# Summing the squares of the input chunks on TensorE, tile by tile in PSUM, in a two-layer hybrid decoder

**Profiler page.** One profiled execution on the slowest core, in us unless ns is written; L12 is line 12 of the kernel. 1 busy time (PEld: TensorE's weight loads), 2 busy tenths in 40 slices (PEclk: granted clock), 3 DMA queues, 4 the chain that ended last, 5 costly groups with the idle time before them and its releaser, 6 DMA issues.

```text
span 558.4 us, 8646 instructions; the slowest of 8 cores (548.2 to 558.4 us)
## 1 busy us (share of the span) xinstructions
PE 515.7 (92%) x3083; PEld 491.0 (88%) x3083; DVE 447.8 (80%) x718; ACT 371.4 (67%) x653; POOL 259.6 (46%) x223
## 2 busy tenths in 40 slices
PE   7779998999998999899987899999999998889993
PEld 6469988999997999799977799999999986789992
DVE  3288999989999999999799877697475889469742
ACT  4458889899778878878876345555444757458531
POOL 0056644534753365339877243423134337744531
PEclk9899999999998999899999799999999999999997
DMA  2599471130244000132323237343255522237104
GB/s 103 173 282 101 37 50 29 33 61 17 29 30 51 8 1 1 43 110 79 111 76 113 62 117 235 104 150 107 96 172 175 179 76 76 77 114 234 45 5 76
DMA packets 22226, 50.84 MB, mean 91 GB/s; under 512 B 4136, under 2 KB 12072, under 8 KB 22056
## 3 DMA queue, kind: packets, MB, share of 16 engines
q1 hardware_dynamic: 22184, 50.30, 35.2%
HBM read 48.67 MB, written 1.62 MB: 90 GB/s over the span
## 4 chain that ended last, share of the span: by engine, by line
DVE 35%; PE 32%; issue 12%; POOL 8%; ACT 6%; DMA 3%; SPq 2%; POOLq 0%; ACTq 0%; DVEq 0%
PE psum L1446 30%; DVE conv_out L1064 7%; DVE root_then_scan L1106 6%; DVE operand_a L1030 4%; POOL w_split L590 3%; DMA w_raw<-w_big 3%; DVE w_split L1041 3%; DVE psum L1075 2%; DVE inv_rms L1035 2%; POOL input_then_h L605 2%; SPq L519 2%; DVE psum L1047 2%; DVE decay L1091 2%; DVE input_then_h L1082 1%; POOL conv_lo L612 1%
## 5 line engine op out<-in xcount | busy, mean ns | idle before, releaser
L1446 PE MATMUL psum<-operand_a,w_split 128*128 128x420 f32 (+4 forms) x1392 | 268.5, 347 | 20.0 <-DVE operand_a L1030 8.0
L1446 PEld LDWEIGHTS psum<-operand_a,w_split 128*128 128x128 f32 x1392 | 249.3, 193 | 30.6 <-DVE operand_a L1030 13.0
L1446 PE MATMUL psum<-operand_b_hi,w_split 128*128 128x260 f32 (+2 forms) x576 | 123.7, 304 | 1.1 <-DVE gate_half L1120 0.9
L598 POOL TENSOR_TENSOR square_sum<-square_sum,square 128x420 f32<-128x420 f32 (+3 forms) x55 | 60.5, 1100 | 89.4 <-ACT square L756 88.1
L1446 PEld LDWEIGHTS psum<-operand_b_hi,w_split 128*128 128x128 f32 x576 | 95.6, 188 | 3.2 <-issue 2.7
L1446 PE MATMUL psum<-operand_b_lo,w_split 128*128 128x260 f32 (+2 forms) x288 | 86.8, 301 | 0.0
L1064 DVE SCALAR_TENSOR_TENSOR conv_out<-psum,vec,conv_out 128x416 f32<-128x416 f32 (+1 forms) x120 | 76.7, 639 | 8.4 <-ACT conv_out L788 6.9
L612 POOL TENSOR_TENSOR conv_lo<-conv_out,conv_hi 128x416 fp32r<-128x416 f32 (+1 forms) x40 | 44.1, 1103 | 80.6 <-ACT conv_hi L748 74.7
L1041 DVE TENSOR_TENSOR w_split<-w_raw,w_split 128x1024 fp32r<-128x1024 f32 x53 | 77.8, 1470 | 2.8 <-ACT w_split L742 2.8
L742 ACT ACTIVATE w_split<-w_raw 128x1024 fp32r<-128x1024 f32 x68 | 71.2, 1049 | 8.8 <-DMA w_raw<-w_big 8.6
L1477 PE MATMUL psum<-conv_hi,w_ri 128*128 128x416 f32 (+1 forms) x160 | 50.8, 353 | 5.3 <-DVE input_then_h L1082 3.8
(11 more groups left out here) (167 smaller groups left out, 765.0 us busy)
## 6 DMA issues: line engine op xcount, KB each, us to landing
w_raw<-w_big SPq DMA_DIRECT2D x68, 512.0 KB, 3.8
x_then_resid<-x SPq DMA_DIRECT2D x24, 210.0 KB, 6.3
w_pairs_raw<-w_pairs SPq DMA_DIRECT2D x8, 256.0 KB, 3.3
x_then_resid<-x SPq DMA_DIRECT2D x8, 208.0 KB, 12.2
x_then_resid<-x SPq DMA_DIRECT2D x8, 194.0 KB, 4.6
y_out<-x_then_resid SPq DMA_DIRECT2D x4, 260.0 KB
w_ri_raw<-w_ri SPq DMA_DIRECT2D x1, 1024.0 KB, 13.8
p_raw<-p SPq DMA_DIRECT2D x1, 388.0 KB, 7.0
```

Source lines behind the costliest of these rows:

```text
L598: nc.gpsimd.tensor_tensor(ACC[:, 0:w], ACC[:, 0:w], SQ[:, k % 2, 0:w], ALU.add).then_inc(added[o].sem, 1)
L1446: ins = nc.tensor.matmul(bank(p), w_part(j, part)[:, row + k, :], x, start=(k == 0 and n == 0), stop=(k == nk - 1 and n == 2))
```

**Starting point.**

| | us |
|---|---|
| time, median of 3 runs | 558.41 (558.39 to 558.89) |
| the profiled execution's own time | 560.14 |
| its span, slowest core (all cores: 548.2 to 558.4) | 558.4 |
| TensorE busy (PE) | 515.7 (92%) |
| VectorE busy (DVE) | 447.8 (80%) |
| ScalarE busy (ACT) | 371.4 (67%) |
| GpSimd busy (POOL) | 259.6 (46%) |

**Task.**

```python
def _rmsnorm(x, g):
    xf = x.astype(jnp.float32)
    xf = xf * lax.rsqrt(jnp.mean(xf * xf, axis=-1, keepdims=True) + EPS)
    return (xf * g.astype(jnp.float32)).astype(x.dtype)

def _trunk(x, p, lru_h, conv_st, kc, vc, weights):
    ...
    for i in range(DEPTH):
        u = _rmsnorm(h, norm_g[i])
        if i % N_MIXERS == 0:
            ...
            y, hl, cn = _mixer_a(u, h0, cprev, w_in_a[j], conv_w_a[j], ...)   # projection, conv of 4 taps, gates, scan
```

**Modification.** The squares of chunks 1 to 4 are no longer added on GpSimd. TensorE multiplies each squared tile by the matrix of ones and accumulates the eight products in the PSUM bank, two steps (`SUM_LAG`) after ScalarE made the squares, behind the projection of that step. The squares go through a ring of three buffers (the two of before and the buffer of the former sum); ScalarE waits for the sum that read a buffer before it writes it again. The norms behind the first layer's input keep GpSimd's additions.

```diff
@@ -189,6 +189,7 @@
 LAG = 3
 XC_RING = LAG + 1
 SQUARES_FIRST = {2: (0, 1), 3: (2, 3), 4: (4, 5), 5: (6, 7)}
+SUM_LAG, SQ_RING = 2, 3
 SQUARES_IN = {1: (0, 1), 2: (2, 3), 3: (4,), 4: (5,), 5: (6, 7)}
 WAKE = KT * (LAST + 1)
 
@@ -418,6 +419,12 @@
                 return AXE[:, REC_SLOTS.index(slot), part, skip:width(g)]
             return AX[:, slot - sum(r < slot for r in REC_SLOTS), part, skip:width(g)]
 
+        def x_square_of(g, k):
+            if not g:
+                return TR[:, k, 0:width(0)]
+            i = (KT * (g - 1) + k) % SQ_RING
+            return (SQ[:, i, 0:width(g)] if i < 2 else ACC[:, 0:width(g)])
+
         def xh(g, k):
             return XH[:, k, 0:width(g)]
 
@@ -469,6 +476,7 @@
         squared = {o: stage("sq_" + o) for o in norms}
         added = {o: stage("add_" + o) for o in norms}
         ms_done, root_done = stage("ms_done"), stage("root_done")
+        summed = stage("summed")
         before_sample = stage("before_sample")
         xb_done, tap_first, tap_done = stage("xb_done"), stage("tap_first"), stage("tap_done")
         xc_hi, xc_lo = stage("xc_hi_done"), stage("xc_lo_done")
@@ -589,12 +597,12 @@
                 pool.wait_ge(w_hi.sem, w_hi.at(j + 1))
                 nc.gpsimd.tensor_tensor(w_part(j, 1), w_raw(j), w_part(j, 0).bitcast(F32), ALU.subtract).then_inc(w_lo_pool.sem, 1)
 
-            def add_square(o, k, n, before=0):
+            def add_square(o, k, n):
 
                 w = norm_width(n)
-                pool.wait_ge(squared[o].sem, squared[o].at(KT * before + k + 1))
+                pool.wait_ge(squared[o].sem, squared[o].at(k + 1))
                 if k >= 2:
-                    pool.wait_ge(added[o].sem, added[o].at((KT - 1) * max(0, before - 1) + k - 1))
+                    pool.wait_ge(added[o].sem, added[o].at(k - 1))
                 nc.gpsimd.tensor_tensor(ACC[:, 0:w], ACC[:, 0:w], SQ[:, k % 2, 0:w], ALU.add).then_inc(added[o].sem, 1)
 
             def input_term(t):
@@ -669,20 +677,12 @@
                     input_term(t)
                 if 0 < s <= WAKE:
                     conv_low(s - 1)
-                if 0 < g < LAST:
-                    for k in SQUARES_IN.get(m, ()):
-                        if k:
-                            add_square("in0", k, g + 1, g + 1)
                 if 0 < s < RING - 3:
                     split_low(s + 3)
                 if s == KT + 1:
                     pool.wait_ge(state_in.sem, state_in.at(2))
                     pool.wait_ge(before_sample.sem, 1)
                     nc.gpsimd.tensor_copy(BEFORE_SAMPLE[:, :, 1:], CST[:]).then_inc(before_sample.sem, 1)
-                if g == 0:
-                    for k in SQUARES_FIRST.get(m, ()):
-                        if k:
-                            add_square("in0", k, 1, 1)
                 if g > LAST and m >= 2:
                     y_low("y0", m - 2)
                 if g >= LAST:
@@ -747,18 +747,24 @@
                     act.wait_ge(ri_done.sem, ri_done.at(t - 1))
                 nc.scalar.activation(XCH[:, t % 2, 0:flat(t)], XC[:, t % XC_RING, 0:flat(t)], ACT.Copy).then_inc(xc_hi.sem, 1)
 
-            def square(o, k, n, src, before=0):
+            def square(o, k, n, src):
                 w = norm_width(n)
-                if k == 0 and n:
+                if k == 0:
                     act.wait_ge(ms_done.sem, ms_done.at(n))
-                if k > 2 and n:
-                    act.wait_ge(added[o].sem, added[o].at((KT - 1) * max(0, before - 1) + k - 2))
-                nc.scalar.activation(TR[:, k, 0:w] if n == 0 else ACC[:, 0:w] if k == 0 else SQ[:, k % 2, 0:w], src,
-                                     ACT.Square).then_inc(squared[o].sem, 1)
+                if k > 2:
+                    act.wait_ge(added[o].sem, added[o].at(k - 2))
+                nc.scalar.activation(ACC[:, 0:w] if k == 0 else SQ[:, k % 2, 0:w], src, ACT.Square).then_inc(squared[o].sem, 1)
 
             def x_square(g, k):
                 act.wait_ge(x_in[k].sem, x_in[k].at(arrivals(g)))
-                square("in0", k, g, xh(g, k), g)
+                if KT * g + k >= KT + SQ_RING:
+                    n = KT * (g - 1) + k - SQ_RING
+                    of, last = divmod(n, KT)
+                    if last == KT - 1:
+                        act.wait_ge(ms_done.sem, ms_done.at(of + 2))
+                    else:
+                        act.wait_ge(summed.sem, summed.at((KT - 1) * of + last + 1))
+                nc.scalar.activation(x_square_of(g, k), xh(g, k), ACT.Square).then_inc(squared["in0"].sem, 1)
 
             def x_high(g, k):
                 if k < EARLY and g > 1:
@@ -1461,6 +1467,14 @@
                     pe.wait_ge(root_done.sem, root_done.at(n))
                 nc.tensor.matmul(PSUM[:, BANK_MS, 0:w], ONE[:], ACC[:, 0:w], start=True, stop=True).then_inc(ms_done.sem, 1)
 
+            def sum_square(g, k):
+
+                pe.wait_ge(squared["in0"].sem, squared["in0"].at(KT * g + k + 1))
+                if k == 0:
+                    pe.wait_ge(root_done.sem, root_done.at(g))
+                ins = nc.tensor.matmul(PSUM[:, BANK_MS, 0:width(g)], ONE[:], x_square_of(g, k), start=(k == 0), stop=(k == KT - 1))
+                ins.then_inc(summed.sem if k < KT - 1 else ms_done.sem, 1)
+
             def keep_busy(n):
 
                 for _ in range(n):
@@ -1613,8 +1627,9 @@
                 if 0 <= s - LAG < TILES:
                     gate_products(s - LAG)
                 project(s, ready, half, None, frees)
-                if g < LAST and m == KT - 1:
-                    mean_square("in0", g + 1, (KT - 1) * (g + 1))
+                if g < LAST:
+                    for k in (SQUARES_IN if g else SQUARES_FIRST).get(m - SUM_LAG, ()):
+                        sum_square(g + 1, k)
             for c in range(O0, NPROD):
                 kind, m = ORDER[c]
                 p = BASE + c
```

**Forecast.** With TensorE and VectorE both nearly full in the chunk loop, TensorE was to become the only limit: 558.4 us plus 20.2 of added sums minus 8 given back is about 570.5 us, range 565 to 577.

**Effect.** Change in run time: +0.71%.

The kernel after takes 562.27 us (median of 20 runs), the kernel before 558.42 us in the same comparison: the ratio is 1.0071, with a 95% interval of 1.0052 to 1.0089.

The account below looks back on a forecast made before the run.

Parts of the forecast that it names:

- the right sign: Whole kernel: predicted slower, chance 0.95, against 0.03 for faster and 0.02 for within 0.2%.
- TensorE becomes the only limit: Loop over chunks 0 to 3: added sums need about 5.0 us per chunk, TensorE has some 4 us to spare.
- The price of a sum: TensorE, sums of squares: 0.72 us each; four chunks times seven more make 20.2 us.
- the time given back: Loop over chunks 0 to 3: part of TensorE's idle time closes, about 8 of the 16 us.
- the 16 us of waits, gaps and lower clock: TensorE, 60 to 240 us: 869 matmuls at full pace take 164 of 180 us, leaving some 16 us.
- the waits for the operands' remainders at chunk starts: TensorE at chunk starts: 5.4 us of waits for new operands, expected to stay in part.
- taking away the additions alone gives nothing: GpSimd: 28 additions of about 1.19 us each removed; nothing on the path waits for them, so no gain.
- ScalarE's stalls for a free square buffer: ScalarE: stalls of a tile or less each, absorbed by the three tiles between convolution and gates.

**Why the forecast had the right sign and missed the size.**

The main cause: the loop over the chunks was paced by VectorE, and the change made TensorE its pace. The 28 new sums, 0.70 us each (0.67 for the seven with 396 columns), are 19.4 us of TensorE, and the kernel grew by only 4 us: some 15.5 us of them went into time in which TensorE had been waiting for VectorE or running slower matmuls behind such a wait. This is shown by a kernel that kept GpSimd's additions and only had 28 matmuls of this kind added: it took 1.0049 of the time before (1.0018 to 1.0079), as the change did (1.0071, 1.0052 to 1.0089), and its chunks 1 to 3 took the same 153.7 us. Once that idle time is full, the price is paid whole: another 28 sums on top lengthened a chunk by 4.95 us, which is seven times 0.70. The forecast was 570.5 us, with a range of 565 to 577; 562.27 us was measured.

Step by step:

- That TensorE becomes the only limit was right. From 60 to 240 us it went from 171.5 busy us to 180 of 180. The chain that ended last ran mostly over VectorE in the loop before (21% of it the convolution's taps, 17% the scan), and runs over TensorE alone after.
- The price of a sum was right: 0.72 us was read, 0.70 us measured, for an fp32 matmul of 420 columns against 0.189 us for one of the fp32r products, which is 3.7 times as much. The Trainium skill's page "FP8 and Floating Point Precision", in TensorE Precision Notes, has true fp32 take four passes through the array; the trace comes near that, with 3.7 times.
- The step that failed is the time given back: 8 us were assumed, half of the 16 us of waits, gaps and lower clock counted from 60 to 240 us, and some 15.5 us came back. The forecast let part of the waits for the operands' remainders at chunk starts stay. They vanished: TensorE waited 5.4 us for them from 71 to 255 us before, and 0.0 after. The forecast also contradicted itself here, as an engine that is the only limit keeps no such waits: with all 16 us back its own sum, 558.4 + 20.2 - 16, gives 562.6 us. A chunk now takes 51.3 us, of which VectorE is busy for 46.8, so it has time to make the remainders of the next chunk before TensorE asks for them. Even with GpSimd's additions kept, and the remainders as slow as 880 ns, TensorE did not wait for one once the matmuls were in.
- The count of 16 us stopped at 240 us, and a smaller part of the gain lies behind that. The stretch from the last sum of chunk 3 (219 us before) to the next norm (360 us) has no more matmuls than before, and fell from 140.7 to 132.6 us, 5.5 of these 8.1 us ahead of the 240 us. The waits of 2.5 us for remainders at the start of chunk 4 are gone, and so are about 1.7 us lost in the 15 slow matmuls behind them and some 1.8 us of later waits of the gate matmuls for VectorE and ScalarE. That VectorE enters chunk 4 without a backlog would explain this, but was not tested by itself. Of the other 2 us, more than 1 us is one tile of slower matmuls near 311 us behind a wait that both kernels have, so it needn't be the change's doing. Chunks 1 to 3 by themselves cost 5.7 us for 14.5 us of sums.
- That taking away the additions alone gives nothing was wrong, though it didn't decide the result. With them removed, one of eight squares summed and TensorE's sums as many as before, the kernel took 0.9876 of the time (0.9812 to 0.9940). No engine waited for an addition, but with them VectorE's instructions took longer: in chunks 1 to 3 the remainders, which read two operands from SBUF, took 928 ns on average with the additions and 640 without, while an instruction with one operand in PSUM took 594 and 596. The Trainium skill's page "SBUF — State Buffer", in Who interferes with whom, has a VectorE instruction with two SBUF inputs contend with a GpSimd instruction that reads SBUF; the trace agrees for the remainders, as all nine that took over 1 us ran beside a GpSimd instruction, three beside additions and six beside its gate product. The scan, which also has two SBUF inputs, did not get shorter (1569 and 1604 ns). In the change this gain shows no effect, as VectorE is no longer the limit.
- That ScalarE's stalls for a free square buffer are absorbed was right: it waited 6.3 and 1.8 us for sums from 75 to 229 us, and chunks 1 to 3 were as long as in the kernel with two buffers, kept additions and added matmuls, which lacks these waits.

What stays open: what the lower clock by itself cost. In chunks 1 to 3 and behind them idle time of TensorE makes up 9.6 us of what came back in the profiled executions, and slower matmuls 7.3 us; waits and slow matmuls went away together in every run that had the added matmuls. The matmuls aren't needed to keep the clock up there: with the additions removed and none added, it was 1.00 in chunks 1 to 3 as well. The 4.0 us of the first stretch are not parted from its scatter over cores, 63.9 to 71.2 us before. The 28 sums on top of the change were paid in full in the one execution that was traced (582.2 us); the shortest of four took 575.1 us.

**What to carry to other kernels.**

Where two engines are both some 95% busy in a loop, work added to the one that is not the pace first fills its idle time, and only what is left over costs: here 4 of 19.4 us, and then all of the next 28 sums in the traced run. Work out the new time as the larger of the two engines' needs, not as the old time plus a share of the addition. Count what comes back behind the loop too, as the stretch behind this one became 8.1 us shorter. And work on an engine that nobody waits for can still cost time, when it makes the instructions of the engine that sets the pace longer.

**What the runs showed of the hardware.**

Removing GpSimd additions that no engine waited for made the kernel 1.2% faster (0.6 to 1.9%). The remainders on VectorE, with two operands in SBUF, had taken up to 1.56 us beside a GpSimd instruction and 0.61 to 0.65 us without one; not every meeting costs, as one remainder of 0.65 us ran wholly beside an addition. An fp32 matmul stands in the trace as two records with two weight loads, so 28 sums add 56 matmuls to the profile's count (3083 to 3139).
